# Weight pieces brought in as two DMAs of 64 partitions each, with the issues paced by halves

**Trace summary.** How to read it: one execution, slowest core, us unless ns; L and a number is a source line. 1 busy time by engine, 2 the same in 40 slices (tenths; PEclk the granted TensorE clock), 3 DMA queues, 4 the chain that set the end, 5 groups by cost and what they waited for, 6 DMA issues and landing times.

```text
span 556.1 us, 7329 instructions; the slowest of 8 cores (552.0 to 556.1 us)
## 1 busy us (share of the span) xinstructions
PE 455.9 (82%) x3092; PEld 252.0 (45%) x3092; DVE 112.8 (20%) x231; ACT 102.1 (18%) x188; POOL 32.7 (6%) x51
## 2 busy tenths in 40 slices
PE   0999999999999999999999766666767666756666
PEld 0999677868877757545433222112222222212122
DVE  0951744475362200210000000000000000000002
ACT  2851643334332302112000000000000000000001
POOL 1383000100010000011000000000000000000000
PEclk9999999999999999999999999999999999999999
DMA  7999999999999999999999999999999999999996
GB/s 230 328 345 343 336 340 334 336 345 341 342 341 321 338 349 345 335 344 323 341 342 342 345 342 338 338 343 336 334 346 339 344 340 339 342 338 344 337 341 220
DMA packets 26706, 185.56 MB, mean 334 GB/s; under 512 B 3121, under 2 KB 3634, under 8 KB 4402
## 3 DMA queue, kind: packets, MB, share of 16 engines
q1 hardware_dynamic: 26448, 185.03, 97.6%
q10 hardware_dynamic: 226, 0.07, 0.1%
HBM read 184.83 MB, written 0.26 MB: 333 GB/s over the span
## 4 chain that ended last, share of the span: by engine, by line
DMA 97%; PE 2%; issue 0%; DVE 0%; SPq 0%; ACT 0%
DMA raw<-weights 25%; DMA raw_x<-weights 23%; DMA raw_late<-weights 23%; DMA raw_b<-weights 12%; DMA area_a<-weights 8%; DMA raw_own<-weights 3%; DMA area_c<-weights 2%; PE bank L835 1%; PE bank L836 0%; PE bank L837 0%; PE bank L863 0%; PE bank L872 0%; DVE w_split L1289 0%; ACT w_split L627 0%; DVE mix L1591 0%
## 5 line engine op out<-in xcount | busy, mean ns | idle before, releaser
L872 PE MATMUL bank<-raw_late,area_c 128*64 128x512 f32 x272 | 65.3, 600 | 22.2 <-DMA raw_late<-weights 22.2
L872 PE MATMUL bank<-raw_x,area_c 128*64 128x512 f32 x200 | 48.3, 601 | 17.6 <-DMA raw_x<-weights 17.6
L1570 DVE COPY area_e<-bank 128x512 f32<-128x512 f32 x11 | 7.6, 692 | 258.8 <-PE bank L872 258.8
L872 PE MATMUL bank<-raw,area_c 128*64 128x512 f32 x160 | 38.4, 601 | 16.5 <-DMA raw<-weights 16.5
L813 ACT ACTIVATE area_e<-bank 128x512 f32<-128x512 f32 x11 | 6.6, 597 | 239.5 <-PE bank L872 239.5
L872 PEld LDWEIGHTS bank<-raw_late,area_c 128*64 128x64 f32 x272 | 18.2, 136 | 63.4 <-issue 39.2
L872 PE MATMUL bank<-raw_b,area_c 128*64 128x512 f32 x120 | 29.1, 600 | 12.5 <-DMA raw_b<-weights 12.5
L872 PEld LDWEIGHTS bank<-raw_x,area_c 128*64 128x64 f32 x200 | 12.9, 136 | 46.0 <-issue 23.8
L835 PE MATMUL bank<-u_store,w_split 128*128 128x256 f32 x64 | 19.3, 302 | 14.1 <-DVE w_split L1289 14.1
L872 PEld LDWEIGHTS bank<-raw,area_c 128*64 128x64 f32 x160 | 10.4, 136 | 41.0 <-issue 23.4
L872 PE MATMUL bank<-area_a,area_c 128*64 128x512 f32 x80 | 20.7, 647 | 7.9 <-DMA area_a<-weights 7.9
(11 more groups left out here) (263 smaller groups left out, 639.8 us busy)
## 6 DMA issues: line engine op xcount, KB each, us to landing
raw_x<-weights SPq DMA_DIRECT2D x45, 1024.0 KB, 9.3
raw<-weights SPq DMA_DIRECT2D x40, 1024.0 KB, 9.4
raw_late<-weights SPq DMA_DIRECT2D x39, 1024.0 KB, 9.2
raw_b<-weights SPq DMA_DIRECT2D x27, 1024.0 KB, 9.2
area_a<-weights SPq DMA_DIRECT2D x14, 1024.0 KB, 9.4
raw_own<-weights SPq DMA_DIRECT2D x6, 1024.0 KB, 9.2
raw_x<-xw SPq DMA_DIRECT2D x2, 1024.0 KB, 12.2
area_c<-weights SPq DMA_DIRECT2D x1, 1024.0 KB, 9.6
```

The source lines that it names most:

```text
L872: mm = pe.matmul(ps[T * k:T * k + T, :], tile(k), w[:, k, :], start=start and T * k >= added, stop=stop, skip_group_check=added > 0)
L1570: dve.tensor_copy(up_sb, bank[ffn_bank(g, 1)][:, :]).then_inc(up_copied, 1)
```

**Starting point.**

| what | value |
|---|---|
| time, median of 2 runs | 587.35 us (585.75 to 588.95) |
| the profiled execution's own time | 557.79 us |
| span of the profiled execution, slowest core | 556.1 us |
| spans of the 8 cores | 552.0 to 556.1 us |
| busy TensorE / VectorE / ScalarE / GpSimd | 82% / 20% / 18% / 6% |
| share of the DMA queue that carries the weights | 97.6% of 16 engines' span |
| bytes moved by the core | 185.56 MB, mean 334 GB/s |

**Task.**

```python
u = rms_norm(h, norm1_w[l]).astype(dtype)
proj = jnp.matmul(u, w_in[l]).astype(jnp.float32)
mq, mk, mv, mo, mi, mf, aq, ak, av = jnp.split(proj, split_points, axis=-1)
...
mix = jnp.concatenate([hm, ha], axis=-1).astype(dtype)
h = h + jnp.matmul(mix, w_out[l])

u2 = rms_norm(h, norm2_w[l]).astype(dtype)
ff = jax.nn.silu(jnp.matmul(u2, w_gate[l])) * jnp.matmul(u2, w_up[l])
h = h + jnp.matmul(ff, w_down[l])
```

**Patch.** Each weight piece but the last two is moved by two DMAs, of partitions 0 to 63 and 64 to 127, in place of one of 128. The first signals the slot's semaphore as before, the second one of four new semaphores in turn; consumers of a piece wait for both. The pacing begins with the fourth piece in place of the seventeenth. The lower half of piece p waits for the upper half of piece p - 3, and the upper half of piece p for the lower half of piece p - 2, so each half waits for the one five places back.

```diff
--- before.py
+++ after.py
@@ -45,7 +45,8 @@
 OWN_COLS = D // HALVES
 NEG = -1e30
 
-PACED_FROM, PACED_BY = 16, 3
+PACED_FROM, PACED_BY = 3, 3
+UPPER = 4
 
 
 OFF_MQ, OFF_MK, OFF_MV, OFF_MO, OFF_GATES = 0, 512, 1024, 2048, 3072
@@ -363,6 +364,7 @@
         bank = [ctx.enter_context(nc.psum_tensor(f"bank{i}", [P, COLS], F32)) for i in range(8)]
 
         piece_landed = [sem(f"piece_landed{i}") for i in range(SLOTS)]
+        upper_landed = [sem(f"upper_landed{i}") for i in range(UPPER)]
         x_landed = [sem(f"x_landed{i}") for i in range(X_IN_SLOTS)]
         tile_hi, tile_lo, last_landed = sem("tile_hi"), sem("tile_lo"), sem("last_landed")
         almost_landed, other_copied, half_landed = sem("almost_landed"), sem("other_copied"), sem("half_landed")
@@ -492,7 +494,7 @@
             for p in range(N_PIECES):
                 if p >= PACED_FROM:
 
-                    sp.wait_ge(piece_landed[SLOT[p - PACED_BY]], 16 * LANDING[p - PACED_BY])
+                    sp.wait_ge(upper_landed[(p - PACED_BY) % UPPER], 16 * ((p - PACED_BY) // UPPER + 1))
                 wait_slot(SLOT[p], BEFORE[p], p <= A_LAST[SLOT[p] - A0_SLOT] if A0_SLOT <= SLOT[p] < KEY_SLOT else False)
                 slot = piece_at(SLOT[p])
                 half = CHUNK * COLS
@@ -509,7 +511,11 @@
                     sp.dma_start(slot[:, 0:half], weights[p, :, 0:half]).then_inc(half_landed, 16)
                     sp.dma_start(slot[:, half:2 * half], weights[p, :, half:2 * half]).then_inc(piece_landed[SLOT[p]], 16)
                     continue
-                sp.dma_start(slot, weights[p, :, 0:PIECE * COLS]).then_inc(piece_landed[SLOT[p]], 16)
+                sp.dma_start(slot[0:T, :], weights[p, 0:T, 0:PIECE * COLS]).then_inc(piece_landed[SLOT[p]], 16)
+                if p >= PACED_FROM:
+
+                    sp.wait_ge(piece_landed[SLOT[p - PACED_BY + 1]], 16 * LANDING[p - PACED_BY + 1])
+                sp.dma_start(slot[T:P, :], weights[p, T:P, 0:PIECE * COLS]).then_inc(upper_landed[p % UPPER], 16)
                 if p == 1:
                     load_x(1)
                 if p == 2:
@@ -610,6 +616,7 @@
                     return
                 i = PLACE[c]
                 act.wait_ge(piece_landed[SLOT[c // 2]], 16 * LANDING[c // 2])
+                act.wait_ge(upper_landed[c // 2 % UPPER], 16 * (c // 2 // UPPER + 1))
                 if i >= DEPTH:
 
                     act.wait_ge(chunk_used, SPLIT[i - DEPTH] + 1)
@@ -624,6 +631,7 @@
                     if n == 0:
 
                         act.wait_ge(piece_landed[SLOT[0]], 16)
+                        act.wait_ge(upper_landed[0], 16)
                         act.activation(w_hi[:, 0, kt, :], chunk_at(0)[:, kt, :], ACT.Copy).then_inc(tile_hi, 1)
 
             def square(n):
@@ -845,6 +853,7 @@
                         pe.wait_ge(half_landed, 16)
                     else:
                         pe.wait_ge(piece_landed[SLOT[c // 2]], 16 * LANDING[c // 2])
+                        pe.wait_ge(upper_landed[c // 2 % UPPER], 16 * (c // 2 // UPPER + 1))
                 elif c == CHUNKS - 1:
                     pe.wait_ge(almost_landed, 16)
                 elif c == CHUNKS - CHUNK - 1:
```

**Estimate beforehand.** The prediction took the weight stream to bound the kernel almost everywhere. From 587.35 us it added 0 us for most terms and 3 us for writing one half of the partitions: about 590 us, range 563 to 645 us.

**Effect.** The edit cost 42.6% of the run time.

The changed kernel takes 812.82 us (median of 11 runs, 792.76 to 822.65) against 566.42 us of the kernel before (median of 10 runs). The ratio is 1.426, with a 95% interval of 1.418 to 1.435, and it compares the fast runs alone, as some executions of either kernel come out a few per cent slower. So the change makes the kernel 43% slower. The profiled execution took 812.77 us. What counts in its trace is the DMA rate. It fell on all eight cores, from 334 to 336 GB/s before to 229 to 246 GB/s after, over spans of 755.9 to 811.0 us.

What follows compares the result with a forecast made beforehand.

Steps and rivals of the forecast that it cites:

- bound by its weight stream: Almost everywhere in the kernel TensorE waits for data; time changes only if the stream's rate changes or it runs dry.
- keep the queue from running dry: In the weight queue, four halves, 6.2 us of work, are still queued when the next is issued: 0 us.
- SyncE's longest wait for a slot: In SyncE's issuing of pieces, taken as 4.5 us, below the 6.2 us of work still queued.
- finer pacing: In the weight stream, it may keep the sixteen engines closer together and gain a per cent.
- a second completion for each piece: In the weight stream, it may cost as much as finer pacing gains, a per cent.
- Whether the engines keep their rate when all of them write one half of the partitions: In the DMA writes of each half, shown by no row; allowed 3 us.
- strongest way to the slow side: In the weight stream, sixteen engines crowd on one half of the partitions and hinder each other: 55 us added, 642 us.
- The tenth: The part of the weight stream supposed to run at half its rate, adding 55 us.
- The sum: For the whole kernel, 587.35 + 3, about 590 us.
- the chances: For the whole kernel: faster by over 2% 0.27, within 2% 0.35, slower by over 2% 0.38.

**Why the prediction was wrong.**

The prediction was 590 us, in a range of 563 to 645 us. The measured time is 812.82 us against 566.42 us, 43% slower.

The main cause: each DMA of the change writes 64 neighbouring partitions, and the sixteen DMA engines then need about 573 ns of engine time for a row of 8 KB in place of 384 ns. The stream of weights, which bounds the kernel, falls from 340 to about 224 GB/s. Two runs show it. One brought the even partitions in one DMA and the odd ones in the other, with all else as in the change, and took 579.5 us, where partitions 0 to 63 and 64 to 127 took 812.82 us. The other read the same even and odd rows of memory in the same order, but wrote them to partitions 0 to 63 and 64 to 127, and took 807.03 us. So the loss comes with the partitions that a DMA writes.

Point by point:

- The prediction held that the kernel is bound by its weight stream, so that the time changes only with the stream's rate or if the stream runs dry. Right: 97% of the chain that ended last is DMA before the change and 98% after it, and the time went up as the rate went down (334 to 229 GB/s on the core of the profile).
- It held that five halves in flight, 2.5 MB, keep the queue from running dry, and put 0 us. Right: the queue of the weights was busy for 99.7% of sixteen engines' span. One reading on the way was wrong. It took 4.5 us for SyncE's longest wait for a slot, but the trace of before has longer ones, of 5.1 and 5.4 us (line, releaser, total us, times, longest us), which are still under the 6.2 us of work that it counted as queued:

```profile
SPq L472 <- ACT seen L634: 5.1, 1, 5.1
SPq L512 <- DVE w_split L1277: 9.6, 4, 5.4
```

- It held that finer pacing may gain a per cent and a second completion for each piece cost as much. Near enough: with the same count of DMAs and the same pacing, but even and odd partitions, the kernel took 579.5 us against 571.73 us before, and six of its cores had the spans of before. Four DMAs of 32 spread partitions for a piece took 574.92 us.
- "Whether the engines keep their rate when all of them write one half of the partitions is what no row shows, and I allow 3 us for it." This is the step that failed. The term was about 240 us: the split by partitions alone, with the pacing of before, took 815.82 us, with the kernel before at 575.70 us on the same chip.
- As its strongest way to the slow side the prediction named that the engines crowd on one half of the partitions, with 642 us if a tenth of the stream ran at half its rate. This named the right side, the writing, and had the extent wrong. It was not a tenth of the stream at half the rate but all of it at about two thirds: the GB/s row after the change stands between 218 and 273 in every slice but the last. The tenth was worked out from no row, and it set the upper end of the range.
- The sum started from 587.35 us, the median of two runs of the kernel before; ten runs gave 566.42 us. These 21 us are small beside the loss.
- Of the chances the largest, 0.38, stood on a slowdown by over 2%, and that is what came. But it was hardly larger than the 0.35 on no change, and the forecast of 590 us was itself within 2% of before. So this is no sign that the size was foreseen.

The Trainium skill, "SBUF — State Buffer", section "Door 1: The DMA port swizzle", says that partitions 0 to 63 reach 8 of the 16 ports, and lists 196 GB/s for them against 328 GB/s for 128 partitions, a ratio of 0.60. This case agrees in direction, with a smaller loss: 224 against 340 GB/s, 0.66. An estimate from that page's ratio would have been 556.1 / 0.60, about 930 us, against a measured span of 811.0 us. The Trainium skill, "DMA: Bandwidth & Descriptors", section "Rules for kernel authors", says that two transfers to disjoint halves of the partitions serialize and should be one transfer of 128. As to the advice, the split alone at 815.82 us agrees. That one half follows the other is not the loss by itself: even and odd partitions, also in two DMAs issued one behind the other, took 579.5 us.

The rival causes, and what speaks against each. The number of DMAs and the pacing: with the halves cut by columns, 585.18 us against 575.70 us before. The rows read from memory: with the lower partitions filled from the even rows and the upper from the odd ones, still 807.03 us. Fewer than 128 rows in a DMA as such: with even and odd partitions, 579.5 us. What was not run is a DMA that reads 64 neighbouring rows of memory and writes spread partitions.

What stays open is how the sixteen engines come to hinder each other. That one DMA must reach both halves of the partitions is not enough: with partitions 32 to 95 in one DMA and the rest in two more the kernel took 776.38 us, and the middle DMA took 1.98 us and the outer two 2.34 us together, against 1.54 us for 512 KB at the old rate. Nor does the size of the block set the rate: eight DMAs of 16 neighbouring partitions took 842.98 us, hardly more than the change with its blocks of 64. By the table of ports in the Trainium skill, "SBUF — State Buffer", section "Door 1: The DMA port swizzle", 16 neighbours reach 4 ports and 64 neighbours 8. If one DMA's ports alone set the rate, the eight DMAs of 16 would have taken about twice the time of the change, and they did not. The runs fit the view that engines collide when neighbouring rows of a DMA put several of them on one path at the same moment, and drift past each other when the rows are spread. But which engine writes which row of a DMA of 64 rows is not in the trace, so this is argued and not shown. Nor is spreading alike at every distance: in the run with eight DMAs of partitions eight apart the engines needed 465 ns for a row of 8 KB, between the 384 ns of before and the 573 ns of the change.

**What to carry to other kernels.**

A kernel that lives on its weight stream should bring its data in DMAs that write all 128 partitions. If a transfer has to be cut, cut it by columns (585.18 us here), or take every second or fourth partition (579.5 and 574.92 us), and not a block of neighbours (812.82 us). When the DMA engines show busy in every slice, look at bytes per slice as well, or at the engine time for each row: busy at 224 GB/s and busy at 340 GB/s print the same nines. If the one thing that a change does to a bounding resource has no row in the trace, the range must hold that resource's full loss, not a token of a few microseconds.

**What the runs showed of the hardware that was not expected.**

- The place of the rows decides, not their number: 64 neighbouring partitions in a DMA gave 224 GB/s, 64 partitions two apart 323 to 341 GB/s in most slices, 32 partitions four apart 311 to 339 GB/s, with rows of 8 KB in all three.
- Blocks of neighbours lie close together whatever their size: 842.98 us with blocks of 16, 812.82 us with blocks of 64, and 776.38 us with a block of 64 across the middle and one of 32 on each side.
- In the fast stream a row of 8 KB takes 309 ns of one DMA engine in most records; in the slow one the median is 578 ns and 1% take at most 320 ns. The loss is spread over all rows.
- An issue on SyncE has a price that depends on the shape: 0.33 us for 128 partitions, 0.47 us for 64 (neighbours or two apart), 0.59 us for 16 partitions eight apart. Eight of the last kind for 1 MB made SyncE the limit, at 909.43 us with the DMA engines busy 72.3%.
- A longer queue on the slowed stream lengthened the landings and not the rate: 11.6 us with 2.5 MB in flight and 13.2 us with up to 3 MB, at means of 229 and 228 GB/s.
